# Two-layer streaming encoder: fewer TensorE waits in the attention, and another order of VectorE's LayerNorm work

**Profile.** The page is one execution under the profiler, slowest core; times in us unless marked ns, Lnnn a source line. Parts: engine busy times, 40 slices in busy tenths (PEclk is TensorE's granted clock), DMA queues, the critical chain, the costliest instruction groups (busy, mean ns, idle before and its releaser), DMA issues.

```text
span 3229.0 us, 58941 instructions; the slowest of 8 cores (3212.1 to 3229.0 us)
## 1 busy us (share of the span) xinstructions
PE 3166.0 (98%) x18958; PEld 1453.3 (45%) x18958; DVE 2176.7 (67%) x3520; ACT 1432.2 (44%) x2188; POOL 679.8 (21%) x774
## 2 busy tenths in 40 slices
PE   7999999999999999999999999999999999999998
PEld 3444444444444444444455454444444444444443
DVE  4778784856648567474588888888557476485575
ACT  4556542423324334242777777763223232242331
POOL 5665702122021220221000000002121120211212
PEclk9999999999999999999999999999999999999999
DMA  8889988789798997796555555459456355464561
GB/s 148 169 172 182 185 212 258 208 197 234 188 252 215 206 239 217 220 215 176 177 167 171 174 184 176 156 177 317 162 167 221 128 179 185 165 215 133 177 206 63
DMA packets 210378, 612.87 MB, mean 190 GB/s; under 512 B 112144, under 2 KB 112400, under 8 KB 167824
## 3 DMA queue, kind: packets, MB, share of 16 engines
q1 hardware_dynamic: 202608, 541.81, 53.3%
q0 software_dynamic: 7472, 67.29, 16.0%
HBM read 558.88 MB, written 138.94 MB: 216 GB/s over the span
## 4 chain that ended last, share of the span: by engine, by line
PE 89%; DVE 4%; issue 3%; DMA 2%; ACT 1%; SPq 1%; DVEq 0%; POOL 0%; ACTq 0%; POOLq 0%
PE psb L335 37%; PE psb L501 18%; PE psb L520 12%; PE psb L343 11%; PE psb L434 2%; PE psb L479 2%; DMA ring<-wc 1%; PE psb L489 1%; PE psb L615 1%; PE psb L620 1%; PE psb L387 1%; PE psb L660 1%; SPq L1481 1%; PE psb L666 1%; DMA ring<-wsrc 1%
## 5 line engine op out<-in xcount | busy, mean ns | idle before, releaser
L335 PE MATMUL psb<-xb,ring 128*128 128x512 bf16 x6368 | 1383.6, 380 | 7.8 <-DMA ring<-wc 5.0
L335 PEld LDWEIGHTS psb<-xb,ring 128*128 128x128 bf16 x6368 | 623.4, 98 | 763.0 <-issue 15.7
L825 ACT ACTIVATE cb<-psb,zero,vec 128x512 f32<-128x512 f32 x352 | 273.0, 775 | 848.9 <-PE psb L335 846.1
L501 PE MATMUL psb<-ring,gbuf 128*128 128x512 bf16 x2640 | 572.2, 379 | 0.4 <-DVE ple L1131 0.4
L501 PEld LDWEIGHTS psb<-ring,gbuf 128*128 128x128 bf16 x2640 | 258.2, 98 | 312.4 <-issue 1.6
L941 DVE TENSOR_TENSOR R<-R,psb 128x512 f32<-128x512 f32 x128 | 83.2, 679 | 462.7 <-PE psb L501 445.7
L896 ACT ACTIVATE Pt<-psb,zero 128x1024 bf16<-128x1024 f32 (+3 forms) x312 | 329.5, 1078 | 65.1 <-PE psb L620 63.2
L817 ACT ACTIVATE ge<-cb,vec 128x512 f32<-128x512 f32 x352 | 253.3, 720 | 226.2 <-DVE cb L1069 225.8
L1332 POOL TENSOR_TENSOR rs<-mv,epst 128x1 f32<-128x1 f32 x128 | 39.3, 307 | 1484.1 <-DVE mv L949 1484.1
L1363 POOL TENSOR_TENSOR R<-R,alpha_t 128x1024 f32<-128x1024 f32 x64 | 149.3, 2354 | 761.4 <-DMA R<-res 761.4
L1066 DVE SCALAR_TENSOR_TENSOR cb<-psb,vec,cb 128x511 f32<-128x511 f32 x352 | 263.8, 749 | 48.5 <-ACT gh L829 15.7
(11 more groups left out here) (130 smaller groups left out, 3245.1 us busy)
## 6 DMA issues: line engine op xcount, KB each, us to landing
ring<-wc SPq DMA_DIRECT2D x304, 1024.0 KB, 7.0
res<-R SPq DMA_DIRECT2D x96, 512.0 KB, 8.5
R<-res SPq DMA_DIRECT2D x96, 512.0 KB, 11.3
wc<-wsrc POOLq DMA_DIRECT2D x44, 1024.0 KB, 16.1
zrow<-zn SPq DMA_DIRECT2D x96, 256.0 KB, 9.6
ring<-wc SPq DMA_DIRECT2D x32, 768.0 KB, 16.0
X<-xN SPq DMA_DIRECT2D x32, 512.0 KB, 17.5
out<-R SPq DMA_DIRECT2D x31, 512.0 KB, 3.5
```

Of the source, the lines that this page charges most:

```text
L335: i = pe.matmul(ps[b], lhsT=w[:, kc * 512 + col:kc * 512 + col + 128], rhs=src[:, kc, :], start=kc == 0, stop=kc == 7)
L501: i = pe.matmul(ps[bs[tb]], lhsT=gbuf[:, j, tb * 128:tb * 128 + 128], rhs=slot(L)[:, j8 * 512:j8 * 512 + 512], start=j == 0, stop=j == NFF ...
L825: act.activation(out=cb[j % 3][:, :], in_=ps[b], func=AF.Identity, bias=zero[:, :], scale=vcol(dw, 2 * NFF + j)).then_inc(*c_act.up((s, t, ...
```

**Timings so far.**

- time, median of 3 runs: 3568.32 us (3384.91 to 3806.18)
- profiled execution: its own time: 3230.52 us
- its span on the slowest core: 3229.0 us (cores 3212.1 to 3229.0)
- TensorE (PE) busy: 3166.0 us, 98%
- VectorE (DVE) busy: 2176.7 us, 67%
- ScalarE (ACT) busy: 1432.2 us, 44%
- granted TensorE clock: 0.997 to 0.999 on all cores

**Computes.**

```python
def chunked_rel_attention(x, w_qkv, rel_bias, w_o):   # CHUNK 64, 16 heads of 64
    q, k, v = jnp.split(x @ w_qkv, 3, axis=-1)
    # each chunk of 64 queries sees its own chunk and the 8 before it (576 keys)
    def one_chunk(args):
        qc, c = args
        kb = lax.dynamic_slice_in_dim(k, c * CHUNK, BAND, axis=1)
        vb = lax.dynamic_slice_in_dim(v, c * CHUNK, BAND, axis=1)
        sc = jnp.einsum('bqhd,bkhd->bhqk', qc, kb).astype(jnp.float32) * scale + bias
        sc = jnp.where((key_pos >= 0)[None, None, None, :], sc, NEG_INF)
        pr = jax.nn.softmax(sc, axis=-1).astype(vb.dtype)
        return jnp.einsum('bhqk,bkhd->bqhd', pr, vb)
    out = lax.map(one_chunk, (q, jnp.arange(nc)))
    return out.reshape(bsz, s, D_MODEL) @ w_o
# then, in every layer:
x = layer_norm(DEEPNORM_ALPHA * x + mix, ln_mix_g[i], ln_mix_b[i])
```

**Patch.** On TensorE, the first output projection of a tile waits for bank 4's last emptying (pair 7) and no longer for each of the eight, and `weigh` waits for V's blocks 2 and 3 and no longer for all four. On VectorE, `z_half` moves from behind the last unit of a pair to right behind that unit's multiplication, ahead of the half step of that unit; `z_moments` stays at the end of the pair. The half steps are dealt out anew: those of pairs 0 to 2 are one step further on, and pair 6 now does four (units 1 to 4, at unit 1 ahead of `norm`) where it did three.

```diff
--- before.py
+++ after.py
@@ -549,8 +549,7 @@
                 w = slot(LC[W_O + h])
                 b = open_bank(("C", t, "z", tb, h), FILL)
                 if h == 0 and tb == 0:
-                    for p in range(8):
-                        pe.wait_ge(*B.emptied(("po", t, p)))
+                    pe.wait_ge(*B.emptied(("po", t, 7)))
                 for kc in range(8):
                     i = both_halves(b, ao[(t + NT) % 2][:, kc, :], tb * 128, w[:, kc * 512:kc * 512 + 512], kc)
                     if kc == 7:
@@ -650,7 +649,7 @@
                         if m:
                             pe.wait_ge(B.free[q], m)
                 if p in (0, 4) and i == 0:
-                    for tb in range(4):
+                    for tb in (2, 3):
                         pe.wait_ge(*B.emptied(("vt", t, p // 4, tb)))
                 pe.wait_ge(*pb_dve.at(n))
                 for hp in range(2):
@@ -1168,6 +1167,11 @@
 
             def attention(t):
                 for p in range(8):
+                    rows = ()
+                    if t > 1 and p == 0:
+                        rows = (t - 2, 3, 1)
+                    if t and p:
+                        rows = (t - 1, p - 1, 0) if p < 5 else (t - 1, p - 5, 1)
                     for i in range(lastu(t) + 1):
                         n = unit_at[t, p, i]
                         pt, q0, c0 = Pt[n % 4], qlo(t, i), 512 - 128 * i
@@ -1192,26 +1196,23 @@
                                 dve.wait_ge(*ps_dve.at(m))
                                 dve.tensor_tensor(out=Psum[m % 2][:, :, :], in0=Psum[m % 2][:, :, :], in1=Psum[(m - 1) % 2][:, :, :],
                                                   op=ALU.add).then_inc(*four_dve.up((t, p)))
+                        if i == 4 and rows:
+                            z_half("C", *rows)
                         if 2 <= i and t > 1 and p < 3:
-                            half_step(t - 2, 3 * p + 4 + i)
-                        if i == 4 and t > 1 and p == 2:
-                            half_step(t - 2, 15)
+                            half_step(t - 2, 3 * p + 5 + i)
                         if i and t == 0 and p < 4:
                             z_step("B", NT - 1, 3 * p + i - 1)
-                        if i >= 2 and 1 <= t < NT - 1 and p >= 6:
-                            half_step(t - 1, 3 * p - 20 + i)
+                        if i and 1 <= t < NT - 1 and p == 6:
+                            half_step(t - 1, i - 1)
+                        if i >= 2 and 1 <= t < NT - 1 and p == 7:
+                            half_step(t - 1, i + 2)
                         if i >= 2 and t == NT - 1 and p >= 6:
                             z_step("C", t - 1, 3 * p - 20 + i)
                         if i == 1:
                             if t or p:
                                 norm(*((t, p - 1) if p else (t - 1, 7)))
-                    if t > 1 and p == 0:
-                        z_half("C", t - 2, 3, 1)
-                        z_moments("C", t - 2, 3, 1)
-                    if t and p:
-                        h, tb = (0, p - 1) if p < 5 else (1, p - 5)
-                        z_half("C", t - 1, tb, h)
-                        z_moments("C", t - 1, tb, h)
+                    if rows:
+                        z_moments("C", *rows)
                     if p == 7 and t == NT - 1:
                         z_half("C", t - 1, 3, 1)
                         z_moments("C", t - 1, 3, 1)
```

**Outcome.** About level: a run takes 0.23% less time than it did.

| | before | after |
|---|---|---|
| time, median of 19 executions | 3227.91 us | 3221.44 us |
| ratio, with its 95% interval | | 0.9977 (0.9968 to 0.9985) |
| profiled execution: its own time | 3230.52 us | 3218.73 us |
| its span on the slowest core | 3229.0 us | 3217.2 us |
| TensorE busy, page | 3166.0 us | 3159.0 us |

The kernel is 0.23% faster (0.15 to 0.32%), which is 7.4 us (5 to 10) of 3228. Executions of either kernel can be far longer, as the three of the table before were, and such executions are left out of the ratio: one of the kernel after took 3499.3 us with four cores at a granted clock of 0.907 to 0.915, while the other four, at 0.998 and 0.999, were done in at most 3218.1 us.

The account below looks back on a forecast made before the run. TensorE was taken to bound the kernel, with only its idle time winnable. Minus 2, minus 1.6, minus 1, plus at most 1 gave 4 to 5 us; 3568 us less 5 us is 3563 us, range 3330 to 3730 us.

Parts of the forecast that it names:

- three gains: TensorE's attention: waits before output projections under 2 us, waits on V's banks below 1 us, earlier row-half read 1.6 us.
- sum by mechanism: Attention: minus 2, minus 1.6, minus 1, plus at most 1, about 4 to 5 us of the 3229.0 us span.
- the base: Whole kernel: 3568 us as level, with the range taken from three timed runs spread from 3385 to 3806 us.
- The bound by idle time: Attention: only TensorE's idle time can be won, about 0.7 us in 110, some 4 us in 600.
- Satisfied waits: TensorE drops seven waits before a tile's first output projection, under 2 us, and two before V's banks, below 1 us.
- VectorE's earlier read of a projection's result: Pairs 0 to 2, 6 and 7: PSUM bank free 0.75 us sooner, taking away up to 1.6 us of waits.
- The delayed norm of pair 6: Pair 6: half step delays the norm by up to 0.75 us, nearly fitting VectorE's 0.74 us idle; at most 1 us.
- the way to the slower side: Pair 6's delayed norm holds back products; even 6 x 5 us is under 1%; slower by over 2%: chance 0.15.

**Why the prediction's three gains were real, and its range and their sizes were off.**

The forecast was no change beyond 2%, with a gain of 4 to 5 us by mechanism, stated as 3563 us in a range of 3330 to 3730 us. The kernel takes 3221.44 us against 3227.91 us, a ratio of 0.9977 (0.9968 to 0.9985), so the range did not hold it. The sum by mechanism was 2 to 3 us too small.

- **The step that failed is the base.** The prediction noted that three timed runs spread from 3385 to 3806 us while the profiled run took 3230.5 us at a full clock on every core, and then took its level and its range from the three. They were no measure of the kernel's level: nineteen executions of the same kernel, the three among them, have their median at 3227.91 us. The profiled execution, with its granted clock of 0.997 to 0.999, gave the right base: its 3230.5 us less the 5 us of the sum is 3225.5 us, 4 us from the measured 3221.44 us.

- **The main cause of the gain: TensorE's stretch in the attention is 6.9 us shorter (656.2 to 649.3 us), and it consists of three losses on TensorE, of like size.** With the single wait for eight at the output projection alone the stretch was 2.5 us shorter; with two waits for four on V's banks alone, 1.6 us; with VectorE's new order alone, 2.6 us. They sum to 6.7 us. By the medians over the eight cores the parts are 2.6, 1.6 and 3.0 us, and the whole is 6.9 us.

- **The bound by idle time failed.** The prediction said that only TensorE's idle time can be won, read 0.5 to 0.8 us of it in each 110 us, and so bounded all gains by about 4 us. 6.9 us were won. In the attention the idle time that the profile shows fell by 4.0 us (14.0 to 10.0), and the busy time of the same matmuls by 2.9 us (642.20 to 639.27): the busy time is a union with modelled ends, and short gaps vanish under them. With V's waits cut alone 1.6 us were won at 16 places, of which the waits view had shown 0.2 us.

- **Each wait that went was an instruction of its own on TensorE.** The Trainium skill, Perfetto Trace Analysis, section Identifying Dependency Chains, says that an instruction that waits on several engines may have EventSemaphore instructions put ahead of it for the further conditions. The waits here, written out one by one in the kernel, show up as such instructions too: the trace of the kernel before has 3628 of them on TensorE and that of the kernel after 3547, 81 fewer, which is 7 waits fewer at the first output projection of 7 tiles and 2 fewer at 16 places of V.

- **Satisfied waits were put at under 2 us and under 1 us; they were worth 2.5 and 1.6 us.** The idle time of TensorE ahead of the first output projection of a tile, in which it waited for nothing that the profile shows (1.9 us in 7 gaps), was the right row to read but only a lower bound. The price is about 50 ns a wait in both places. The strongest rival, that satisfied waits are hidden behind the matmuls in flight, is out: with the same eight waits put ahead of each of a tile's eight output projection groups and not the first alone, 392 more, the kernel was slower by a ratio of 1.0037 (1.0023 to 1.0051) and the stretch 13.3 us longer, 34 ns a wait. The Trainium skill, Advanced Engine Details and Errata, section Network/Comms (under Miscellaneous Facts), gives 50 to 100 ns for reading a semaphore's value from a sequencer on TRN2; no run here shows whether a wait is such a read. In the trace, waits in a row start some 105 ns apart, just above that range, and 34 to 51 ns of a wait reach the matmuls, about its lower end or less.

- **VectorE's earlier read of a projection's result, which frees its PSUM bank, was put at 1.6 us and was worth 2.6 us (3.0 us by the median of the cores).** The mechanism was right in kind but told too broadly (head pairs 0 to 2, 6 and 7 of a tile). The loss was in one place only: in pair 2, two half steps of the LayerNorm stood ahead of the read, and the projection of Q that TensorE makes in pair 3 waited for that very bank, 0.28 us by the waits view and 0.44 us by the start times, in six tiles. With the read put in front alone TensorE's stretch in the attention was 3.4 us shorter, with the half steps dealt out anew alone 3.0 us, and in both this place gained the same 2.7 us as with the two together: one of them would have done.

- **The delayed norm of pair 6 cost nothing that shows; the prediction had put it at no more than 1 us, from the idle time of another pair.** The norm is VectorE's read of bank 4, which frees it, and a half step now stands ahead of it. The 0.74 us of idle time that the prediction held against the half step's 0.75 us was read at pair 4. In pair 6 the idle time before the norm was 0.43 to 0.44 us in all six tiles. The timeline of pair 6 after, core 5, tile 2:

```profile
1705.81 0.69 DVE L1193 TENSOR_TENSOR Psum<-Pt,Pt 128x1024 bf16<-128x1024 bf16 x1
1706.42 0.75 DVE L978 SCALAR_TENSOR_TENSOR R<-R,mv,lg 128x512 f32<-128x512 f32 x1
1707.08 0.69 DVE L1166 TENSOR_TENSOR ao<-psb,rec 128x512 bf16<-128x512 f32 x1
```

  and before:

```profile
1705.41 0.69 DVE L1189 TENSOR_TENSOR Psum<-Pt,Pt 128x1024 bf16<-128x1024 bf16 x1
1706.54 0.69 DVE L1167 TENSOR_TENSOR ao<-psb,rec 128x512 bf16<-128x512 f32 x1 [0.43 <-ACT rec L871]
```

  From the start of the sum (the row on Psum) to the start of the norm (the row on ao) it is 1.27 us where it was 1.13 us, 0.14 us later. TensorE's waits on the norm went from 1.2 to 1.0 us, and the way to the slower side that the prediction named (six stalls of several us) didn't show at all.

**What to carry to other kernels.**

On a TensorE that is busy to 98 or 99%, count the wait instructions: each one that was long satisfied cost some 35 to 50 ns here, and waits that a later one of the same counter implies (the last emptying of a bank implies the earlier ones) can go without risk. Where two engines share two buffers in turn, look for the place where the most work stands ahead of the release: here the stall was there and nowhere else, and either reading first or moving that work took it away. Take the base of a forecast from the execution whose clock is seen, and measure gains of 0.1% by the stretch between two instructions of the stage, not by the whole time.

**What the runs showed that was not expected.**

- A satisfied wait takes 51 ns in TensorE's records, and two in a row start about 105 ns apart (eight ahead of a tile's first output projection: seven steps of 105 or 106 ns in two of the seven tiles, in the others one step is longer, up to 195 ns). A third to a half of that reached the matmuls.
- What comes behind the attention is as steady as the attention itself, and the spread of the kernel's time is at its front. From the last start of the attention's projections to the end of the core's span it is 1076.4 to 1077.1 us on all eight cores of both kernels (on core 5, 3212.1 - 2135.5 = 1076.6 us before and 3207.2 - 2130.6 = 1076.6 us after), while the attention's first projection starts anywhere between 1479.3 and 1496.3 us.
